# Three orders of work, and gate and up columns side by side in products of 512 columns

**Profile.** The page is one execution under the profiler, slowest core; times in us unless marked ns, Lnnn a source line. Parts: engine busy times, 40 slices in busy tenths (PEclk is TensorE's granted clock), DMA queues, the critical chain, the costliest instruction groups (busy, mean ns, idle before and its releaser), DMA issues.

```text
span 1151.6 us, 17718 instructions
## 1 busy us (share of the span) xinstructions
PE 1105.3 (96%) x6477; PEld 957.7 (83%) x6477; DVE 727.1 (63%) x939; ACT 563.7 (49%) x740; POOL 389.2 (34%) x270
## 2 busy tenths in 40 slices
PE   4999999999999999999999999979999999999996
PEld 4887888878887888888888788878999999999992
DVE  6877888774065621222223555579888888888847
ACT  6236677763164200000003222248888888888833
POOL 1403222314222233232330000124666666666610
PEclk9999999999999999999999999989999999999999
DMA  8010000022103111211203442569999999999528
GB/s 255 10 30 11 8 7 13 2 73 73 37 1 101 38 47 46 55 39 53 55 1 113 132 161 95 201 233 359 390 390 364 358 357 367 371 374 392 225 109 344
DMA packets 93739, 181.11 MB, mean 157 GB/s; under 512 B 30704, under 2 KB 68080, under 8 KB 80240
## 3 DMA queue, kind: packets, MB, share of 16 engines
q1 hardware_dynamic: 83312, 163.51, 40.1%
q0 software_dynamic: 10368, 16.80, 4.2%
HBM read 174.50 MB, written 26.74 MB: 175 GB/s over the span
## 4 chain that ended last, share of the span: by engine, by line
PE 83%; DVE 8%; ACT 3%; DMA 2%; issue 2%; SPq 1%; POOL 0%; POOLq 0%; ACTq 0%; DVEq 0%
PE ps L399 23%; PE ps L400 23%; PE ps L401 23%; PE ps L762 3%; PE ps L1009 3%; PE ps L724 2%; PE ps L938 1%; DVE negm L1514 1%; DVE pt_lo L1547 1%; PE ps L1059 1%; DVE we_lo L1846 1%; PE ps L1029 1%; PE ps L925 1%; PE ps L613 1%; DMA yin<-y_dram 1%
## 5 line engine op out<-in xcount | busy, mean ns | idle before, releaser
L1846 DVE TENSOR_TENSOR we_lo<-raw_e,we_hi 128x2048 fp32r<-128x2048 f32 x105 | 240.0, 2287 | 35.5 <-ACT we_hi L1328 35.4
L1328 ACT ACTIVATE we_hi<-raw_e 128x2048 fp32r<-128x2048 f32 x105 | 200.3, 1909 | 0.0
L399 PE MATMUL ps<-ht_hi,w_hi 128*128 128x512 f32 x432 | 170.9, 396 | 2.8 <-ACT u_t L1227 2.4
L400 PE MATMUL ps<-ht_lo,w_hi 128*128 128x512 f32 x432 | 169.1, 391 | 0.0
L401 PE MATMUL ps<-ht_hi,w_lo 128*128 128x512 f32 x432 | 169.0, 391 | 0.0
L399 PE MATMUL ps<-we_hi,xst_hi 128*128 128x256 f32 x560 | 164.0, 293 | 0.4 <-DVE xst_lo L1850 0.4
L401 PE MATMUL ps<-we_hi,xst_lo 128*128 128x256 f32 x560 | 158.3, 283 | 0.0
L400 PE MATMUL ps<-we_lo,xst_hi 128*128 128x256 f32 x560 | 158.2, 283 | 0.0
L393 POOL CAST w_hi<-raw 128x1024 fp32r<-128x1024 f32 x35 | 38.5, 1099 | 277.9 <-PE ps L401 204.7
L1676 DVE TENSOR_TENSOR mix<-ps,mix 128x512 f32<-128x512 f32 x16 | 11.1, 691 | 173.6 <-PE ps L401 173.6
L399 PEld LDWEIGHTS ps<-we_hi,xst_hi 128*128 128x128 f32 x560 | 107.4, 192 | 0.7 <-DVE xst_lo L1850 0.6
(11 more groups left out here) (311 smaller groups left out, 2502.0 us busy)
## 6 DMA issues: line engine op xcount, KB each, us to landing
raw_e<-in_w_exp_gate_dram SPq DMA_DIRECT2D x35, 1024.0 KB, 8.5
raw_e<-in_w_exp_up_dram SPq DMA_DIRECT2D x35, 1024.0 KB, 8.3
raw_e<-in_w_exp_down_dram SPq DMA_DIRECT2D x35, 1024.0 KB, 8.8
raw<-in_w_in_dram SPq DMA_DIRECT2D x27, 512.0 KB, 4.0
yin<-y_dram SPq DMA_DIRECT2D x16, 512.0 KB, 9.4
xin<-in_x_dram SPq DMA_DIRECT2D x8, 512.0 KB, 8.3
xre<-in_x_dram SPq DMA_DIRECT2D x8, 512.0 KB, 5.2
h_dram<-h SPq DMA_DIRECT2D x8, 512.0 KB, 2.9
```

The costliest lines, as they stand in the source:

```text
L399: pe.matmul(dst, st[0], mv[0], start=first, stop=False)
L400: pe.matmul(dst, st[0], mv[1], start=False, stop=False)
L1328: act.activation(we_hi[c % 4][:, :], raw_e[c % NS][:, :], ACT.Copy).then_inc(sem("w_hi_ready"), 1)
L1846: dve.tensor_tensor(we_lo[c % NS][:, :], raw_e[c % NS][:, :], we_hi[c % 4][:, :].bitcast(F32), ALU.subtract).then_inc(sem("w_lo_ready"), 1)
```

**Old kernel.**

| what | value |
|---|---|
| time, median of 3 | 1154.39 us (1153.36 to 1154.99) |
| profiled execution: its own time | 1153.45 us |
| its span in the profile | 1151.6 us |
| granted TensorE clock, mean | 0.989 |
| PE busy | 1105.3 us (96%) |
| VectorE busy | 727.1 us (63%) |
| ScalarE busy | 563.7 us (49%) |
| DMA | 181.11 MB, 157 GB/s in the mean |
| chain that ended last | PE 83%, DVE 8%, ACT 3%, DMA 2% |

**Computes.**

```python
h = _rmsnorm(x, g_attn_norm)
z = h @ w_in                      # 256 | 128 | 32 | u,v 2*512 | gates 2*1024
uv = gelu(uv); v = _layernorm(v)  # then a spatial product, u * sv
x = x + (g_a * attn + g_b * sgu) @ w_out
# MoE: group of 4 by top-1, then 2 experts of its 8; blocks of 128 rows for each expert
hid = silu(xb @ w_eg[e]) * (xb @ w_eu[e])    # xb 128x1024, w_eg and w_eu 1024x256
y   = hid @ w_ed[e]                          # w_ed 256x1024
out = _rmsnorm(x + scattered, g_final)
```

**Patch.** Four things are changed.

- ScalarE's high part of a layer-normed tile of v is made after the gelu of the next half tile, not before it.
- The first two tiles of x for the residual sum are loaded before the router's weights, not after them and `g_ffn`; VectorE scales the router's weights after the first residual sum, not before it.
- VectorE computes the sums for the overflow blocks before it splits the first expert's weights; the rows of the first block are split before the second piece of weights; 48 transposes of the identity stand where 64 stood.
- A load of gate or up weights becomes two loads of 512 KB: the first piece holds the first four of the eight row groups of both gate and up, the second piece the last four. The down weights are also loaded in two parts. Each matmul on a gate and up piece has 512 moving columns, 256 of gate and 256 of up, and a block has 24 of them in place of 48 of 256 columns.

```diff
+                for t in range(2):
+                    sp.dma_start(xre[t][:, :], x_d[t]).then_inc(sem(f"xre_full{t}"), 16)
                 rt = sem("rt_full")
                 sp.dma_start(w_rt[:, :, 0:G], ...)
...
-                    w_d = (wg_d, wu_d, wd_d)[g]
-                    sp.dma_start(raw_e[c % NS][:, :], w_d[bass.ds(src, 1)].rearrange("e p n -> (e p) n")).then_inc(
-                        sem(slot_full(c)[0]), 16)
+                    for i in range(2):
+                        w_d, h = (wd_d, i) if g == 2 else ((wg_d, wu_d)[i], g)
+                        sp.dma_start(raw_e[c % NS][:, i * D:(i + 1) * D], w_d[bass.ds(src, 1)].rearrange("e p n -> (e p) n")[:, h * D:(h + 1) * D]).then_inc(
+                            sem(slot_full(c)[0]), 16)
...
                 for t in range(NT):
                     if t >= 2:
                         sp.wait_ge(sem("x2_ready"), t - 1)
-                    sp.dma_start(xre[t % 2][:, :], x_d[t]).then_inc(sem(f"xre_full{t % 2}"), 16)
+                        sp.dma_start(xre[t % 2][:, :], x_d[t]).then_inc(sem(f"xre_full{t % 2}"), 16)
...
-                    for k in range(KD):
-                        ws = slice(k * DE, (k + 1) * DE)
-                        mm = mm3(pe, ps[:, 2 + q, g * DE:(g + 1) * DE], (xst_hi[q][:, k, :], xst_lo[q][:, k, :]),
-                                 (we_hi[c % 4][:, ws], we_lo[c % NS][:, ws]), k == 0, k == KD - 1)
+                    wh, wl = (w[:, :].rearrange("p (a k f) -> p a k f", a=2, f=DE) for w in (we_hi[c % 4], we_lo[c % NS]))
+                    out_gu = ps[:, 2 + q, :].rearrange("p (a f) -> p a f", a=2)
+                    for i in range(KD // 2):
+                        k = g * (KD // 2) + i
+                        mm = mm3(pe, out_gu, (xst_hi[q][:, k, :], xst_lo[q][:, k, :]),
+                                 (wh[:, :, i, :], wl[:, :, i, :]), k == 0, k == KD - 1)
...
-                keep_on(64)
+                keep_on(48)
...
+                def vn_high(t):
+                    act.wait_ge(sem("ln_ready"), t + 1)
+                    act.activation(st_hi[:, t, :, :], st_f[:, t, :, :], ACT.Copy).then_inc(sem("vn_hi_ready"), 1)
...
                     act.activation(dst, ps[:, jj % 4, :], ACT.Gelu_apprx_tanh).then_inc(sem("gelu_ready"), 1)
+                    for t in v_tiles_after(jj - 1):
+                        vn_high(t)
                     for t in v_tiles_after(jj):
                         act.wait_ge(sem("bn_ready"), t + 1)
                         act.activation(std[:, NT + t:NT + t + 1], bnag[:, t, 1:2], ACT.Sqrt, bias=epst[:, :]).then_inc(sem("ln_std_ready"), 1)
-                        act.wait_ge(sem("ln_ready"), t + 1)
-                        act.activation(st_hi[:, t, :, :], st_f[:, t, :, :], ACT.Copy).then_inc(sem("vn_hi_ready"), 1)
+                vn_high(NT - 1)
...
-                    act.wait_ge(sem(name), it * 16 + (base + 16 * (c // NS + 1)))
+                    act.wait_ge(sem(name), it * 32 + (base + 32 * (c // NS + 1)))
...
-                dve.wait_ge(sem("rt_full"), 128)
-                dve.tensor_tensor(w_rt[:, :, :], w_rt[:, :, :], g_col[:, :].unsqueeze(2).to_broadcast([P, KD, NR]),
-                                  ALU.mult).then_inc(sem("wrt_ready"), 1)
+
+                def router_weights():
+                    dve.wait_ge(sem("rt_full"), 128)
+                    dve.tensor_tensor(w_rt[:, :, :], w_rt[:, :, :], g_col[:, :].unsqueeze(2).to_broadcast([P, KD, NR]),
+                                      ALU.mult).then_inc(sem("wrt_ready"), 1)
...
                     rows_out(t, 0, 2)
                     if t:
                         place(t - 1)
+                    else:
+                        router_weights()
                     normed(t)
...
+                overflow_blocks()
                 low(0, 0, 0)
+                rows_low(0, 0)
                 low(1, 0, 0)
-                overflow_blocks()
-                rows_low(0, 0)
                 low(0, 0, 1)
```

**Predicted.** TensorE was taken to bound the expert stage, with DMA also taken at share 1.00. Savings of 9 (products), 2.2 (gelu), 1 (residual rows) and 2 us (transposes), about 14 us, gave 1140 us, 8 in 10 between 1136 and 1146.

**Outcome.** The edit hardly moved the run time (-0.42%).

| | before | after |
|---|---|---|
| time, median | 1154.39 us | 1148.76 us (7 runs, 1146.39 to 1151.30) |
| ratio, 95% interval | | 0.9958, 0.9947 to 0.9969 |
| profiled execution, its span | 1153.45, 1151.6 us | 1151.30, 1149.4 us |
| PE busy | 1105.3 us | 1098.1 us |
| weight loads busy (PEld) | 957.7 us | 911.5 us |

The kernel is 5.6 us faster by the medians, 3.6 to 6.1 us by the interval, where 14 us were predicted. The profiled execution after is the slowest of the seven.

What follows compares the result with a forecast made beforehand.

Steps and rivals of the forecast that it cites:

- moving the same bytes a little faster ... the lead absorbs that: Expert stage: DMA falls behind by at most 9 us; the ring loads some 27 us ahead, a landing takes 8.6.
- an unlikely case: Expert loads: 4 KB runs lower the DMA rate by a tenth, ending at about 1166 us; slower given 0.04.
- Share 1.00: Expert stage: DMA engines taken at share 1.00 and 381 GB/s while TensorE is busy in all of 100 us.
- The evidence against slower loads: End of the kernel: loads of 4 KB rows at 314 GB/s, share 0.81, speak against a lower rate.
- The products: Expert gate and up: twelve 512-column matmuls for 24 of 256 save 0.25 us a block, about 9 us in 35 blocks.
- The gelu order: Gelu stage: takes away most of PE's 2.4 us wait for u_t; with less slow clock after it, 2.2 us.
- The residual rows: Before the first turns: earlier rows save at most the 2.5 us wait, but the sum awaits g_ffn; 1 us counted.
- The 16 turns less: Identity transposes before the experts: a quarter of 8.81 us, 2.2 us; counted as 2 us as gathered rows may land late.
- The orders together: Outside the expert products: gelu order 2.2 us, residual rows 1 us and fewer transposes 2 us, together 5.2 us.

Runs made afterwards that it cites:

- whole loads: The changed kernel with each piece loaded by one load of 1 MB in runs of 8 KB, products still of 512 columns: 1141.91 us, ratio 0.9893.
- the orders alone: The kernel before with only the changed orders of gelu, residual rows, overflow sums and 48 turns, loads and 256-column products untouched: 1152.09 us, ratio 0.9984.

**Why the prediction was wrong.**

The main cause: the expert weights were now loaded in runs of 4 KB, by two loads for each piece, and these loads cannot follow the faster products. With the loads alone put back to one of 1 MB in runs of 8 KB the kernel took 1141.9 us, against 1148.8 us for the change as made and 1154.4 us before. The prediction was 1140 us (1136 to 1146), with a direction that held and a size that did not: 5.6 us measured for 14 forecast.

- **The step that failed: the loads were counted at their old price ("moving the same bytes a little faster ... the lead absorbs that").** The prediction let the transfers run at the old rate and fall behind by 9 us at most, well within a lead of some 18 us (27 us of pieces loaded ahead, less 8.6 us for a landing). The cost of the new form of the loads stood in the sum as nothing; a shorter run came in only as an unlikely case, with a tenth off the rate. At the old rate the lead did absorb it: with one load of 1 MB in runs of 8 KB and the new products, landings grew from about 8.5 to 13 to 14 us and ScalarE waited for no weights. Measured, the runs of 4 KB cost 3.5% more engine time for a MB (43.1 against 41.6 us). From 950 to 1050 us one load a piece in 4 KB runs moved 363 to 366 GB/s, 8 KB runs 379 to 386, at share 1.00 both, and two loads of 4 KB runs 346 to 360 at share 0.97 to 0.98. Before, a block of 9.62 us went with 374 GB/s in the mean; the same bytes in 9.37 us ask for some 384 GB/s, an estimate from these figures. Faster products and slower loads together used up the lead by about 1000 us, two thirds of the way through the experts. Of the last 105 us PE then lost 5.0 (100.0 busy from 1000 to 1105 us), and ScalarE waited 16.2 us for weights.
- **The loss has two parts, and how it splits is not firm.** With one load for each piece in runs of 4 KB the kernel took 1145.7 us, so by the times 3.8 us of the 6.9 are the length of the run and 3.1 us the second load. From the first product of the experts to the last scatter the profiles show 333.8 us with whole loads, 336.0 with one load in runs of 4 KB and 340.4 with two: 2.2 and 4.4 us. Why a second load costs this was not settled. The two tensors read in turn are not it: with both halves from the same tensor the kernel took 1149.3 us.
- **Share 1.00 was seen, but not what it leaves open.** DMA at share 1.00 and 381 GB/s beside a full PE said that two engines were level, so that any price on a transfer would count. With the new loads and the old products the kernel took 1151.4 us and its expert stage 342.05 us, as long as with the old loads (342.05): at the old pace the slower loads were free. Each half of the change was harmless to the DMA only without the other.
- **The evidence against slower loads was misread.** The 314 GB/s at share 0.81 at the end of the kernel (388 if scaled to full share, in rows of 4 KB) were taken to speak against a price of 4 KB runs. That stretch also stores the result and sends the rows of the last scatter; it is another mixture of transfers, and a difference of 3.5% cannot be read from it.
- **The products: right.** 9 us were forecast. A block went from 9.62 to 9.37 us, and with whole loads the expert stage became 8.3 us shorter (342.05 to 333.79 us; the whole kernel 10.2 us, from 1152.1 with the orders alone to 1141.9 with the products too).
- **The gelu order: 2.2 us forecast and 2.4 came, in part by luck.** From the turns of the spatial weights to the first 512-column matmul after the first spatial products the kernel before needs 60.83 us, the kernel after 58.39. PE's wait for the last gelu (u_t) fell from 2.4 to 0.3 us, and the slow clock behind it went (0.79 before and 1.00 after, from 360 to 365 us). Against that stands a new wait of 0.9 us for the low part of the spatial weights (sp_lo), which the prediction did not foresee: ScalarE makes their high part only after the last tile's work. What the clock gave back made up for it: 1.2 us by an estimate from these figures (2.4 - 2.1 + 0.9), where some 0.4 us were counted.
- **The residual rows: 1 us forecast, about none came.** The prediction's own times gave 0.6 us (646.7 against 647.3). The wait before the first turns stayed at 2.5 us. As the prediction said, the sum waits for `g_ffn`. That load was issued at 641.80 us, against 640.38 before, though the kernel by then led by 1.3 us: the delay was 2.7 us, where 0.9 us were counted for the two loads ahead of it. The issues of the four loads of the router's expert weights had also become longer, 7.22 us in place of 5.40.
- **The 16 turns less: right.** 2 us were forecast, and the lead grew by 1.7 us (1.25 to 2.93), as much as the turns of the identity became shorter (8.81 to 7.12 us).
- **The orders together: 5.2 us forecast, 1.9 measured (0.6 to 3.1).** In their own stages they gave 4.1 us (2.44 and 1.68, and none by the residual rows). The rest went where nothing was forecast. The profiled execution after was 1.15 us late before any changed work, with a granted clock of 0.86 against 0.93 between 75 and 100 us; of six profiles with the changed orders (that with loads of 64 partitions left out) three show this and three do not, and it follows none of the edits. And 2.4 us of lead were lost after the experts: the last 16 matmuls took 8.81 us at a granted clock of 0.81, against 7.12 us at 1.00 before, and the read ahead of them took 8.44 against 7.67 us. The slow matmuls are in five of these six profiles (8.66 to 8.82 us) and not in the sixth (7.12 us). Whether the changed orders bring them was not settled.

**What to carry to other kernels.**

Where an engine is full and the DMA share is 1.00 beside it, a saving on the engine is worth only what the transfers can follow: multiply the bytes of a step by the new pace first, and ask what the same edit does to the run length and the number of transfers. A few per cent of rate look harmless because a deep ring hides them, here for over 200 us; follow the landing times through the whole stage, not in its middle alone. Measure a change between two fixed points of its own stage as well as by whole times: here the whole times hid that the gelu order gave all it was meant to. Try both halves of such a change apart and together, as here the cost appeared only in the combination.

**What the runs showed of the hardware.**

- One load of 1 MB was issued in 0.34 us by SyncE in runs of 8 KB, three times a block; in runs of 4 KB it took at most 0.47 us up to 950 us, and 0.38 to 6.54 us behind that, when the loads had fallen behind. SyncE's queue between 999 and 1030 us with one load in runs of 4 KB (start us, us, line, operation):

```profile
999.52 3.99 SPq L535 DMA_DIRECT2D raw_e<-in_w_exp_up_dram  x1
1004.33 1.99 SPq L535 DMA_DIRECT2D raw_e<-in_w_exp_down_dram  x1
...
1025.79 6.54 SPq L535 DMA_DIRECT2D raw_e<-in_w_exp_gate_dram  x1
```

The same queue with whole loads in runs of 8 KB:

```profile
1004.10 0.34 SPq L535 DMA_DIRECT2D raw_e<-in_w_exp_gate_dram  x1
1007.09 0.34 SPq L535 DMA_DIRECT2D raw_e<-in_w_exp_up_dram  x1
```

So a long issue on SyncE is not by itself a loss: with the products of 256 columns and two loads of 4 KB runs for each piece, issues up to 3.2 us long left the expert stage at 342.05 us, as with the old loads.

- Runs of 4 KB cost 3.5% more DMA time for a MB than runs of 8 KB. The Trainium skill ("DMA: Bandwidth & Descriptors", Why small descriptors are slow (HBM only)) states a fixed overhead of about 3 cycles for each packet against one cycle for 32 bytes; an estimate from that page would be 1.2% (131 cycles for 4 KB, 259 for 8 KB). The direction agrees and the size does not; the measured 3.5% decides.
- Loads of 64 partitions moved 239 GB/s with the DMA engines fully taken, whole loads of 128 partitions 366 to 391 GB/s between 800 and 1050 us. Splitting a transfer by partitions in two took the kernel from 1141.9 to 1345.9 us.
